# First layer: the shared expert's down products moved into the experts' block, the table of rows loaded in the routing's block

## What was changed

In the first layer the four `shared_down` groups and their copies leave the routing's block and become the first work of PE and ScalarE in the experts' block, in PSUM banks 4 to 7. SP loads the down weights of expert 3 there, when the fourth group is done, ahead of its loop. PE waits for the four copies behind the up product of expert 0. `shh` moves from the padded convolution buffer into the last quarter of `kT`, which the fourth copy overwrites. On VectorE the counts come right behind the first hidden product and the gates behind the second. The table gets its buffer and semaphore in `moe_memory`; SP loads the part of the first pass inside the routing's block, in both layers, once all row writes have landed (in the first layer ahead of its wait for `sh_gu` 8). ScalarE loads the next pass's part at the end of a pass, when all scatters have landed, and waits for it, after the last pass too. The second layer's down products stay where they were.

```diff
@@ mixer_and_route, sync
                 expert_load(sp, m, io, r, 2, 2)
+                sp.wait_ge(tabled, 16 * TOPK * TT)
+                sp.dma_start(r.table[:], m.TAB.rearrange("(b p e) c -> b p e c", p=P, e=NE)[0]).then_inc(r.table_in, 16)
                 sp.wait_ge(sh_gu, 8)
                 expert_load(sp, m, io, r, SHARED, SHARED, (0, 1))
-                sp.wait_ge(sh_y, TT)
-                expert_load(sp, m, io, r, SHARED, SHARED, (2,))
@@ mixer_and_route, tensor
                 shared_up(1, 1, 1)
-                for t in range(TT):
-                    shared_down(t)
-                pe.wait_ge(sh_out, TT)
@@ mixer_and_route, scalar
                 for n in range(4):
                     hidden(n // 2, n % 2)
-                for t in range(TT):
-                    act.wait_ge(sh_y, t + 1)
-                    act.activation(r.shared[:, t * D:(t + 1) * D], bank2(m, 2 * (t % 2)), ACT.Copy).then_inc(sh_out, 1)
@@ mixer_and_route, vector (gates() and counts() hold what stood in line before)
-                for n in range(4):
-                    shared_hidden(n)
+                shared_hidden(0)
+                counts()
+                shared_hidden(1)
+                gates()
+                shared_hidden(2)
+                shared_hidden(3)
@@ route, sync
+                sp.wait_ge(tabled, 16 * TOPK * nt)
+                sp.dma_start(r.table[:], m.TAB.rearrange("(b p e) c -> b p e c", p=P, e=NE)[0]).then_inc(r.table_in, 16)
@@ experts, sync
+        else:
+            sp.wait_ge(sh_y, nt)
+            expert_load(sp, m, io, r, SHARED, SHARED, (2,))
@@ experts, tensor
+        for t in range(nt if nt > 2 else 0):
+            if t >= 2:
+                pe.wait_ge(sh_out, t - 1)
+            for n in range(2):
+                for f in range(2):
+                    mm = pe.matmul(m.ps[:, 4 + 2 * (t % 2) + n, :], r.shh[:, f, t * P:(t + 1) * P], wd(m, SHARED)[:, f, n * 512:n * 512 + 512], start=(f == 0), stop=(f == 1))
+            mm.then_inc(sh_y, 1)
...
             up(0, 0, None)
+            if nt > 2:
+                pe.wait_ge(sh_out, nt)
@@ experts, scalar
+        for t in range(nt if nt > 2 else 0):
+            act.wait_ge(sh_y, t + 1)
+            act.activation(r.shared[:, t * D:(t + 1) * D], bank2(m, 4 + 2 * (t % 2)), ACT.Copy).then_inc(sh_out, 1)
...
-            act.wait_ge(pass_done, b + 1)
-            act.dma_start(table[:], m.TAB.rearrange("(b p e) c -> b p e c", p=P, e=NE)[b]).then_inc(table_in, 16)
             gate(0, 0)
...
+            act.wait_ge(pass_done, b + 2)
+            act.dma_start(table[:], m.TAB.rearrange("(b p e) c -> b p e c", p=P, e=NE)[(b + 1) % 4]).then_inc(table_in, 16)
+            act.wait_ge(table_in, b * 16 + 32)
```

More of the change, by code:

```diff
@@ L560, in mixer_and_route @@
         ones_done, empty_done, filled, chain, row_ready, tabled = (s(f"rt_{n}") for n in ("ones", "empty", "filled", "chain", "row_ready", "tabled"))
-        sh_gu, sh_s, sh_c, sh_h, sh_y, sh_out = (s(f"rt_{n}") for n in ("sh_gu", "sh_s", "sh_c", "sh_h", "sh_y", "sh_out"))
+        sh_gu, sh_s, sh_c, sh_h = (s(f"rt_{n}") for n in ("sh_gu", "sh_s", "sh_c", "sh_h"))
         router, shared = shared_weights(m, io, 0)
@@ L816, in shared_up @@
                     mm.then_inc(sh_gu, 1)
-                def shared_down(t):
-                    pe.wait_ge(sh_h, 4 if t else 2)
-                    if t >= 2:
-                        pe.wait_ge(sh_out, t - 1)
-                    for n in range(2):
-                        for f in range(2):
-                            mm = pe.matmul(m.ps[:, 2 * (t % 2) + n, :], shh[:, f, t * P:(t + 1) * P], wd(m, SHARED)[:, f, n * 512:n * 512 + 512], start=(f == 0), stop=(f == 1))
-                    mm.then_inc(sh_y, 1)
                 pe.wait_ge(x_done, TT - 1)
@@ L1108, in _ @@
                 select(TT - 1)
-                for n in range(4):
-                    shared_hidden(n)
-                dve.wait_ge(x_std, TT)
-                link(dve.tensor_tensor(G4, sc, sel, ALU.mult))
-                link(dve.tensor_reduce(v6, G4, AX.X, ALU.add))
-                link(dve.reciprocal(need4, v6))
-                for t in range(TT):
-                    last = dve.tensor_scalar(G4[:, t, :], G4[:, t, :], need4[:, t:t + 1], RSCALE, ALU.mult, ALU.mult)
-                link(last)
@@ L1119, in _ @@
-                dve.wait_ge(row_ready, TT)
-                for k in range(TOPK):
-                    last = dve.scalar_tensor_tensor(pick4[:, k], rank, float(k + 1), G4, ALU.is_equal, ALU.mult)
-                link(last)
-                link(dve.tensor_reduce(r.gk[:, :, 0:TOPK].rearrange("p t k -> p k t"), pick4, AX.X, ALU.add))
-                dve.wait_ge(count_done, 1)
-                link(dve.tensor_copy(cnt, m.ps[0:1, 5, 0:NE]))
-                link(dve.tensor_copy(r.counts[:], cnt))
@@ L1127, in _, with gates @@
-                link(dve.tensor_reduce(mxc, cnt, AX.X, ALU.max))
-                for i in range(4):
-                    link(dve.tensor_scalar(ge[:, i:i + 1], mxc, float(P * i) if i else -1.0, None, ALU.is_gt))
-                link(dve.tensor_reduce(npf, ge, AX.X, ALU.add))
-                link(dve.tensor_copy(r.passes[:, 0:1], npf))
+                def gates():
+                    dve.wait_ge(x_std, TT)
+                    link(dve.tensor_tensor(G4, sc, sel, ALU.mult))
+                    link(dve.tensor_reduce(v6, G4, AX.X, ALU.add))
+                    link(dve.reciprocal(need4, v6))
+                    for t in range(TT):
+                        last = dve.tensor_scalar(G4[:, t, :], G4[:, t, :], need4[:, t:t + 1], RSCALE, ALU.mult, ALU.mult)
+                    link(last)
+                    dve.wait_ge(row_ready, TT)
+                    for k in range(TOPK):
+                        last = dve.scalar_tensor_tensor(pick4[:, k], rank, float(k + 1), G4, ALU.is_equal, ALU.mult)
+                    link(last)
+                    link(dve.tensor_reduce(r.gk[:, :, 0:TOPK].rearrange("p t k -> p k t"), pick4, AX.X, ALU.add))
@@ new lines, in counts @@
+                def counts():
+                    dve.wait_ge(count_done, 1)
+                    link(dve.tensor_copy(cnt, m.ps[0:1, 5, 0:NE]))
+                    link(dve.tensor_copy(r.counts[:], cnt))
+                    link(dve.tensor_reduce(mxc, cnt, AX.X, ALU.max))
+                    for i in range(4):
+                        link(dve.tensor_scalar(ge[:, i:i + 1], mxc, float(P * i) if i else -1.0, None, ALU.is_gt))
+                    link(dve.tensor_reduce(npf, ge, AX.X, ALU.add))
+                    link(dve.tensor_copy(r.passes[:, 0:1], npf))
@@ L1407, in moe_memory @@
     r.cleared = m.sem(f"{L}_cleared")
-    r.sems = (r.hf_done, r.y_done, r.gu_done, r.x_turned, r.y_out, r.h_turned, r.h_out, *r.gu_in, *r.d_in, r.pass_done, r.all_scattered, r.cleared)
+    r.table = sb("table", [P, NE, 2], I32)
+    r.table_in = m.sem(f"{L}_table_in")
+    r.sh_y = m.sem(f"{L}_shared_y")
+    r.sems = (r.table_in, r.sh_y, r.hf_done, r.y_done, r.gu_done, r.x_turned, r.y_out, r.h_turned, r.h_out, *r.gu_in, *r.d_in, r.pass_done, r.all_scattered, r.cleared)
     return r
@@ L1704, in sb @@
         return ctx.enter_context(nc.sbuf_tensor(f"{L}e_{name}", shape, dt))
-    table = sb("table", [P, NE, 2], I32)
+    table = r.table
     ig, isc = sb("ig", [P, UNROLL], I32), sb("isc", [P, UNROLL], I32)
@@ L2214, in build @@
         r.shared = m.kT[:].rearrange("p h n -> p (h n)")
+        r.shh = r.shared[:, 3 * D:4 * D].rearrange("p (f n) -> p f n", f=2)
         with ExitStack() as first:
```

5 lines of the change are left out of this document (3 added, 2 removed).

## The program it belongs to

```python
def moe_ffn(h, router_w, router_b, w_gate, w_up, w_down, sh_gate, sh_up, sh_down):
    scores = jax.nn.sigmoid(h @ router_w)                 # 64 experts
    ... groups, then top_e: six experts for each token, gates normalised, times 2.5
    yb = lax.map(lambda a: swiglu(a[0], w_gate[a[1]], w_up[a[1]], w_down[a[1]]), (xb, block_e))
    routed = zeros.at[row_tok].add(yb * row_gate)
    shared = swiglu(h, sh_gate, sh_up, sh_down)           # every token, hidden width 256
    return routed + shared
```

## The kernel as it stood

| | us |
|---|---|
| median of 3 runs (1898.47 to 1899.53) | 1898.93 |
| the profiled execution | 1896.24 |
| its span | 1894.4 |
| PE busy, share of the span | 1478.6, 78% |
| DVE busy | 906.1, 48% |
| ACT busy | 436.7, 23% |
| POOL busy | 356.5, 19% |
| HBM traffic over the span | 304 GB/s |

### Profiler output for the unedited kernel

How to read it: one execution, slowest core, us unless ns; L and a number is a source line. 1 busy time by engine, 2 the same in 40 slices (tenths; PEclk the granted TensorE clock), 3 DMA queues, 4 the chain that set the end, 5 groups by cost and what they waited for, 6 DMA issues and landing times. The chain is left out here.

```text
span 1894.4 us, 27647 instructions
## 1 busy us (share of the span) xinstructions
PE 1478.6 (78%) x7171; PEld 723.5 (38%) x7172; DVE 906.1 (48%) x1947; ACT 436.7 (23%) x890; POOL 356.5 (19%) x595
## 2 busy tenths in 40 slices
PE   5998888597998777787829998864877877878781
PEld 2334336243443333333304565542433333434330
DVE  1796254464654344544436126444544444444444
ACT  3022232121112122212214105421222222222221
POOL 0020024122222222222100000003322222222210
PEclk9999998798999888998968999987989889898895
DMA  9847745399999999999878200055999999999974
GB/s 345 320 156 302 262 152 212 121 372 382 385 375 379 390 384 368 376 347 387 311 288 299 89 0 23 1 227 208 391 398 404 403 392 377 370 401 393 379 285 161
DMA packets 124518, 559.50 MB, mean 295 GB/s; under 512 B 20592, under 2 KB 21920, under 8 KB 85038
## 3 DMA queue, kind: packets, MB, share of 16 engines
q1 hardware_dynamic: 102838, 515.40, 71.1%
q0 software_dynamic: 19200, 37.90, 6.1%
q10 hardware_dynamic: 2424, 5.53, 0.7%
HBM read 543.44 MB, written 32.10 MB: 304 GB/s over the span
## 5 line engine op out<-in xcount | busy, mean ns | idle before, releaser
L1760 PE MATMUL ps<-W,moe_xT 128*64 128x256 f32 x1984 | 277.7, 428 | 129.0 <-issue 90.6
L1760 PE MATMUL ps<-W,att_qT 128*64 128x256 f32 x1632 | 231.0, 433 | 100.2 <-issue 70.1
L1840 DVE STREAM_TRANSPOSE att_qT<-att_v 32x256 f32<-32x256 f32 x616 | 268.1, 435 | 63.1 <-issue 47.6
L1840 DVE STREAM_TRANSPOSE moe_xT<-moe_xg 32x256 f32<-32x256 f32 x528 | 229.7, 435 | 65.6 <-issue 52.1
L1760 PEld LDWEIGHTS ps<-W,moe_xT 128*64 128x64 f32 x1984 | 150.2, 152 | 258.6 <-issue 214.7
L1760 PEld LDWEIGHTS ps<-W,att_qT 128*64 128x64 f32 x1632 | 124.7, 154 | 207.6 <-issue 172.8
L1858 DVE TENSOR_TENSOR att_tmp<-att_tmp,ps 128x256 f32<-128x256 f32 x64 | 27.0, 422 | 240.3 <-ACT att_tmp L1880 240.1
L1858 DVE TENSOR_TENSOR moe_hf<-moe_sl,ps 128x256 f32<-128x256 f32 x64 | 27.0, 421 | 227.3 <-ACT moe_sl L1880 227.2
L1808 PE MATMUL ps<-W,moe_hfT 128*64 128x512 f32 x496 | 119.0, 601 | 3.0 <-issue 3.0
L1763 PE MATMUL ps<-W,att_qT 128*128 128x512 f32 x208 | 101.5, 634 | 23.9 <-issue 18.7
L1808 PE MATMUL ps<-W,att_pdT 128*64 128x512 f32 x408 | 97.1, 596 | 0.4 <-issue 0.3
(11 more groups left out here) (347 smaller groups left out, 1665.4 us busy)
## 6 DMA issues: line engine op xcount, KB each, us to landing
W<-in_moe_w_gate SPq DMA_DIRECT2D x128, 1024.0 KB, 13.2
W<-in_moe_w_up SPq DMA_DIRECT2D x128, 1024.0 KB, 25.6
W<-in_moe_w_down SPq DMA_DIRECT2D x128, 1024.0 KB, 21.1
W<-in_ada_w SPq DMA_DIRECT2D x48, 1024.0 KB, 6.5
W<-y_scratch SPq DMA_DIRECT2D x18, 1024.0 KB, 13.8
W<-in_da_w_qkv SPq DMA_DIRECT2D x6, 2048.0 KB, 10.3
W<-in_cf_w_in SPq DMA_DIRECT2D x3, 2048.0 KB, 24.2
W<-in_cf_w_out SPq DMA_DIRECT2D x1, 4096.0 KB, 13.6
```

The costliest lines, as they stand in the source:

```text
L1760: mm = pe.matmul(up_bank(s)[j * SMALL:(j + 1) * SMALL, :, 0:P], xT[:, s % 2, k, 0:SMALL], up_weights(s, k)[:, :, j * P:(j + 1) * P], start ...
L1840: last = dve.transpose(xT[p * BLK:(p + 1) * BLK, s % 2, :, t * BLK:(t + 1) * BLK], xg[t * BLK:(t + 1) * BLK, s, :].rearrange("t (k p) -> t ...
```

## Forecast, written ahead of the run

The first layer's expert loop was taken as paced by DMA weight loads, so by when they resume at expert 4. Terms: -14.4 + 0.4 + 0.4 = -13.6 us, taking the median from 1898.93 to 1885.3 us, range 1882.5 to 1889.0.

## Measured

Faster: a run takes 0.73% less time than it did.

| | before | after |
|---|---|---|
| median, us (runs) | 1898.7 (4) | 1884.57 (4) |
| lowest to highest | 1897.57 to 1899.53 | 1883.32 to 1885.46 |
| profiled execution, us | 1896.24 | 1883.32 |
| its span, us | 1894.4 | 1881.6 |

The ratio of after to before is 0.9927, 95% interval 0.9913 to 0.9941, so 14.1 us or 0.7% less. Forecast were 1885.3 us and 13.6 us less. The total came out. Two of its steps did not, the start of the new block and the 0.4 us of the second layer, and that they don't show in the total is in part luck.

What follows compares the result with a forecast made beforehand.

Steps and rivals of the forecast that it cites:

- Block end and start: First layer's routing block ends at 335.35 us, 13.54 us earlier; the experts' block starts at 337.96 instead of 351.50.
- Gates hidden: First layer's VectorE: gates and counts, some 7.5 us, hidden by the wait for ScalarE's copies, 3.5 us to spare.
- Path to expert 0: First layer: from the gather buffer's clearing to expert 0's up product, unchanged at 15.87 us.
- The clock on the down products: PE, experts' block: idling lowers the clock, so the 13.90 us of downs lose 2.5 us and end at 354.4.
- Expert 4's load: First layer's expert loop: gate weights of expert 4 issued at 358.5 us, 14.4 us earlier (13.9 to 15.1).
- Second layer, +0.4 us: End of the second layer's routing block: SP's wait and table read issue make it 0.4 us later (0 to 0.8).
- Ends of the passes: End of each expert pass: ScalarE's extra table read fits under 13.3 us of cover, costing 0.2 us per layer.
- The loop: Expert loop carries the shift through whole; rival with 5 us given or taken, 1880.5 or 1890.5 us, chance 0.08.
- The gates beside POOL's row writes: First layer: gates run beside POOL's last six row writes; second layer showed spacing 1.31 us beside them, 1.28 without.
- The late table: Rival, chance 0.09: the table comes late; counted in the 0.91 for faster by more than about 0.2%.
- PE as the bound: Rival: clock stays at 0.50 through all downs, 27.8 us, ending at 365.8; 1896.6 us, chance 0.05.
- the slower case: Rival, first pass's end: table read held behind row reads, and ScalarE with it, +22 us; 1907 us, chance 0.04.

Runs made afterwards that it cites:

- e3: The changed kernel with VectorE's old order, all four hidden products, then gates, then counts; 1887.17 us, ratio 0.9939 to the kernel before.
- e4: The changed kernel with the gather buffer cleared in four instructions, each gather waiting for its own; 1880.02 us, ratio 0.9898 to the kernel before.
- e9: The changed kernel with down products for only two of the four token tiles; 1886.31 us, ratio 0.9938 to the kernel before.
- e2: The kernel before with only the table part of the change, down products not moved; 1898.85 us, ratio 1.0002 to the kernel before.
- e7: The changed kernel without POOL's wait for the row writes to land, in both routing's blocks; 1881.14 us, ratio 0.9919 to the kernel before.
- e1: The changed kernel without its table part, ScalarE issuing the read behind its four copies; 1901.10 us, ratio 1.0014 to the kernel before.
- e5: The changed kernel with the first pass's table read as ScalarE's first instruction in the experts' block; 1885.91 us, ratio 0.9925 to the kernel before.
- e10: The changed kernel with tile 0's down products at the end of the routing's block; 1887.49 us, ratio 0.9937 to the kernel before.
- e11: The changed kernel with tile 0's downs at the routing block's end and the clearing in four; 1877.96 us, ratio 0.9903 to the kernel before.

## Afterwards

### Why the prediction was right, and where it was not

- **Last work of VectorE and SP: right. Block end and start: wrong.** I had VectorE and SP end last, at 335.3; they ended at 334.71 and 334.77. The 2.61 us behind them, taken over from before, failed. The engine that left last was POOL, with its DRAIN of 3.66 us and the next block 5.31 us behind the landing, where the prediction used POOL only to time SP's wait. While the down products stood in the block it had 13 us to spare: 330.02 plus the 8.34 us from write to clearing in after are 338.36, against 351.50. The clearing came at 339.69 instead of 337.96, 1.73 us late. Only 0.40 of them are the passage (8.34 us behind the last row write, where 7.94 were forecast), 0.29 are the slower row writes, and 1.04 stood ahead of the change. So the wrong path cost little in the number: the forecast's VectorE, 5.3 us behind the write, would have been nearly as late as POOL is. The rows to see it were there: POOL's DRAIN in the kernel before, over at 336.2, and in the earlier trace rows 3.4 us from the end of the write to the next block, which I used as a bound on the landing alone. In truth the landing takes 1.16 us (SP's issue at 333.49, the write's end at 332.33), and most of the rest is POOL's DRAIN.
- **Gates hidden: right.** The third hidden product started at 332.02, with everything moved ahead of it done, and the fourth waited another 1.83 us for ScalarE, where 3.5 us to spare were forecast; e3 shows the price without the reorder, 7.0 us.
- **Path to expert 0: right,** 15.88 us after the clearing, 15.87 forecast.
- **The clock on the down products: right in kind, small in size.** 16.84 - 13.90 = 2.94 us lost, for which I took 2.5 (bounds 1.7 to 3.0). The tie I forecast, 353.83 and 354.4, came as 355.57 and 355.64. e4 and e9 show that it is one.
- **Expert 4's load: 359.49 instead of 358.5.** The late start counts only 0.8 us here, not 1.73: PE begins 0.89 us before VectorE, and I had both at 338.0. With 0.44 for the clock, less 0.25 for the end, that is the 1.0 us. The gain was 13.48 us from the start of the execution, below the bounds of 13.9 to 15.1 given for it, which left no room for the 1.33 us by which the last row write was late. Told from that write the load was forecast at 28.48 us and came at 28.14, a gain of 14.81, inside the bounds. There the block's start helped: PE was forecast 7.98 us behind the write, and came after 7.45.
- **Second layer, +0.4 us: wrong in size,** within its 0 to 0.8. It was 0.02 (4.54 and 4.52, e2 4.51). SP's issue, 0.33 us from 1281.50, stands beside POOL's DRAIN, 1.05 us from 1281.7, and is hidden by it. e7 took 0.69 us off the same stretch through POOL alone. Both misses are the same oversight: POOL's leaving was no term.
- **Ends of the passes: right.** The table's read is issued at 958.47 beside the row reads, VectorE's first sum follows 5.52 us later (5.35 before), and ScalarE works 13.5 us after the first row read (13.3 before), not held. The 0.2 us put down for each layer are too small for these runs to show in the time. In the trace the read's queue moves 0.07 MB from 958 to 964 us with 4.9% of the 16 engines' time, 0.3 us, where at the row reads' rate (1.40 MB, 68.3%) it would be 0.2.
- **The loop:** 598.98 instead of 597.80 us. I had it carry the shift whole. In the twelve other versions it took 595.4 to 601.3 us with the same work in it, so 1.2 us can't be put down to the change. The loop does not carry the shift through whole from one execution to the next, as the prediction had it.
- **The sum:** -13.6 forecast, -12.8 in the profiled pair, -14.1 in the medians. In the pair the forecast's 14.4 came as 13.48, its 0.4 as 0.02, its two times 0.2 as nothing seen, and 1.2 us of the loop were not in it. That the rest comes so near is luck as much as a right sum.
- **The gates beside POOL's row writes: little was expected, and little came.** The writes followed each other after 1.28 to 1.34 us, and once after 1.51 (325.92 and 327.43); in the earlier trace rows it was 1.31. Two of the five spacings show a delay, 0.2 us and 0.06. They come back in every version with the gates beside the writes (1.51 or 1.52 us, and 1.34 or 1.35), while in e3, where the gates come behind the writes, all five are 1.28 or 1.29. So the delay goes with VectorE's gates, and at 0.29 us in all it moves the last row write, and with it the block's start. The write at 328.73 lies wholly beside the six two-input instructions (2.10 us from 328.09), and the next one came after 1.28 us.
- **The rivals.** The late table is a term of the 0.91 (0.09) and of the range's upper end, and no run shows it: SP issued the table's read at 333.49, 1.16 us after the last row write's end, and was through at 334.77, while VectorE's gates cost POOL's writes 0.29 us in all. What ended late at POOL was its own leaving, the DRAIN to 337.4. PE as the bound didn't come: the clock was at 1.00 from 346 to 360 us. For the slower case the merge shows the read landing early: issued at 958.47, beside the row reads, it landed 4.5 us later, and ScalarE's first work there is at 971.98.

### What to carry to other kernels

Before you take the longest work out of a block's end, list the last instruction of every engine, the waits and the DRAIN at the block's end among them, GpSimd's above all: what is late next need not be the engine with the last busy row, and its passage need not be the one measured behind another engine (here 5.1 to 5.3 us behind GpSimd, 1.4 to 1.7 behind PE or VectorE). When work moves ahead of an engine's DMA issue in the same queue, look at where the issue goes: in e1 it stood at 356.00 us, behind the four copies, and that alone undid the whole gain, while in e5, ahead of them, it stood at 339.89. Where two paths tie, try the edits in pairs: each alone showed nothing or a loss in the place where they tie, both together 3 us.

### What was not expected of the hardware

- Behind GpSimd, the first layer's routing block took 5.1 to 5.3 us to PE's first product, against 1.4 to 1.7 us behind PE or VectorE (e3, e10, e11). It held to 0.01 us in six kernels, 7.44 or 7.45 us from the write's start. 3.66 us of it are GpSimd's DRAIN at the block's end, which took 1.05 us at the end of the second layer's routing (after); SyncE's took 0.12 us. What makes it so long in one block stays open.
- Six two-input instructions of VectorE lying over one of GpSimd's indirect writes didn't lengthen the time to the next write (1.28 us, after), while the write of 325.92, beside two single ones of 0.4 us, took 1.21 us instead of 0.98.
- PE with less to do made the load behind it later: with half the down products its next product ran at a granted clock of 0.50 and the load behind it came 3.0 us later (e9). After 1.44 and 2.06 us of idleness the clock stayed at 1.00 (e11); after 5.32 us it stood at 0.50 for the first 5.7 us of the down products (after: 0.50 to 344, then 0.98 in the mean over 12 us).
- Work of the same code reached the last row write 2.7 us apart from kernel to kernel, and the expert loop varied by nearly 6 us of 598. For differences of a few us, places in the trace relative to one event tell more than totals.
